# Expert weights in 16 KB pieces, and VectorE transposes that bring items to their order

## The chip, the core and the metric

The kernel runs on one core of a Trainium2 chip. The core has five engines with an instruction stream each: TensorE (PE in the profile; its weight loads are PEld), VectorE (DVE), ScalarE (ACT), GpSimd (POOL) and SyncE (SP). They share an SBUF of 128 partitions, an accumulation memory of eight banks (PSUM), and sixteen DMA engines that move data between DRAM and SBUF. Engines wait for each other by semaphores. The metric is the time of one launch on the device, in microseconds.

## The reference

One layer of an encoder: a token mixer, then a mixture of experts. The change touches only the second. Each of 512 tokens of 1024 features is sent to two of 32 experts of one of four groups:

```
for e in range(N_EXPERTS):
    he = silu(t @ w_gate[e]) * (t @ w_up[e])     # 1024 -> 512, twice
    y = y + combine[:, e:e+1] * (he @ w_down[e]) # 512 -> 1024
```

`combine` is zero except for a token's two experts, so the kernel computes an expert only for the tokens that chose it. All of it is float32. The weights of an expert are three matrices of 2 MB, those of all experts 201 MB.

## The kernel before

Six stages run one after another: the input projection, attention, the delta rule, the output projection with the routing (`route`), and the experts with the sums at the end (`experts`).

The work of `experts` is a list of items. An item is one expert with up to 32 of its tokens (SL = 32); an expert with more tokens has several items. For the inputs here there are 46 items for 32 experts. Three buffers hold the weights of three experts. SP issues the loads (`load_expert`, L1361 to L1372): the gate and up matrices of an expert, as soon as the expert three places earlier has had its last gate product (`s_gu`), and its down matrix, once that one's last down product is done (`s_down`). Each load is 2 MB on one DMA queue (q1 in the profile). As issued now a partition of the destination receives four runs of 4 KB.

An item goes through the engines so:

- DVE writes a selection matrix (L2029). PE multiplies it with the normed tokens (`gather`, L1884): 32 token rows in four strips of 32 partitions, one strip for each quarter of the features, psX. ACT copies psX to SBUF (L1988), PE transposes it in two halves (`transpose_x`, L1891), DVE copies the result to xT (L2035): features on partitions, tokens on columns.
- PE multiplies xT with gate and up (L1901), in the four strips again. ACT takes silu of one half (L1982), DVE multiplies with the other (L2032, `he`). PE transposes `he` (L1908), ACT copies it out (L1985, heT).
- PE multiplies heT with down (L1918). DVE copies the result out of PSUM to one of two halves of `y` (L2038). POOL stores that half to the DRAM tensor `rows` (L1958), waits until the store has landed, and counts `s_free`.

PE gathers the next item while ACT and DVE work on the present one, and transposes the next item's features between the two halves of the down product. DVE's copy to `y` waits for `s_free` (L2037), that is for the store of two items earlier; PE's down product waits for DVE's copy of the item before (L1912). The store's loop on POOL:

```
pool.wait_ge(s_yout, w + 1 + START)
pool.dma_start(dram["rows"][...], y[...]).then_inc(s_store, 16)
pool.wait_ge(s_store, w * 16 + 16)
pool.sem_inc(s_free, 1)
```

The last item's store is issued by ACT (L1995). Then POOL gathers each token's two rows by index (L1968), PE sums them with their weights (L1945), and DVE and ACT norm and add (L2051 to L2064).

Of the kernel before, what the change touches and what calls it, by code (L numbers as in the profile page):

```python
# [24 lines left out]
ACT = mybir.ActivationFunctionType  # L25
AX = mybir.AxisListType

P = 128
T = 512
D = 1024  # L30
TT = T // P
# [14 lines left out]
DE = 512  # L46
# [1313 lines left out]

def load_expert(sp, k, position, place, parts=(0, 1, 2)):  # L1361

    for i in parts:
        name, rows = (("w_gate", KC), ("w_up", KC), ("w_down", DE // P))[i]
        src = k.dram[name][expert_at(position)]
        at = (GATE_UP_AT[place], GATE_UP_AT[place] + SLOT, DOWN_AT[place])[i]
        if i == 2:
            src = src.rearrange("(c p) n -> p c n", p=P)
        else:
            src = src.rearrange("(c p two) n -> p c (two n)", p=P, two=2)  # L1370
            rows //= 2
        sp.dma_start(k.view(at, rows, SLOT // rows), src).then_inc(k.s_expert[place][i], 16)  # L1372

# [436 lines left out]
def experts(k):  # L1812
# [3 lines left out]
    nc, dram = k.nc, k.dram  # L1816
    h2 = k.view(M_H2, TT, D)
    sel = k.view(E_SEL, TT, SL)
    x, silu, he = k.view(E_X, XQ), k.view(E_SILU, HQ), k.view(E_HE, HQ)
    y = k.misc(2 * XQ)  # L1820
    xT = k.view(E_XT, XQ // P, NQ, SL)
    heT = k.misc(NQ, SL)
    gate_up = [k.view(at, 2, KC, DE) for at in GATE_UP_AT]
    down = [k.view(at, DE // P, D) for at in DOWN_AT]
    ROUNDS = NE // BUFFERS
    ident = k.const("ident")
    psX, psXT, psGU, psHT, psY = k.banks[0:5]
    quarters = [slice(q * SL, (q + 1) * SL) for q in range(NQ)]

    s_sel, s_x, s_xout = k.sem("s_sel"), k.sem("s_x"), k.sem("s_xout")  # L1830
    s_xT, s_xTout = k.sem("s_xT"), k.sem("s_xTout")
    s_gu, s_silu, s_he = k.sem("s_gu"), k.sem("s_silu"), k.sem("s_he")
    s_heT, s_heTout = k.sem("s_heT"), k.sem("s_heTout")
    s_down, s_yout, s_store = k.sem("s_down"), k.sem("s_yout"), k.sem("s_store")
    s_free = k.sem("s_free")
    s_last = k.sem("s_last")
# [21 lines left out]
    with nc.Block() as block:  # L1858
# [16 lines left out]
        @block.tensor  # L1875
        def _(pe):
            pe.sem_inc(s_down, START)
            pe.sem_inc(s_heT, START)

            def gather(start, end):  # L1880

                for t in range(start, end):
                    for q, strip in enumerate(quarters):
                        mm = pe.matmul(psX[strip, 0:XQ], sel[:, t, :], h2[:, t, q * XQ:(q + 1) * XQ],  # L1884
                                       start=(t == 0), stop=(t == TT - 1))
                if end == TT:
                    mm.then_inc(s_x, 1)

            def transpose_x():
                for c in range(XQ // P):  # L1890
                    mm = pe.transpose(psXT[:, c * P:(c + 1) * P], x[:, c:XQ:2], ident)  # L1891
                mm.then_inc(s_xT, 1)

            def tile(w, it, j):
                gate_there, up_there, down_there = k.s_expert[j]
                pe.wait_ge(gate_there, it * 16 + 16)
                pe.wait_ge(up_there, it * 16 + 16)
                pe.wait_ge(s_xTout, w + 1)
                for c in range(KC):
                    for q, strip in enumerate(quarters):  # L1900
                        mm = pe.matmul(psGU[strip, 0:2 * HQ], xT[:, c % (XQ // P), c // (XQ // P), :],  # L1901
                                       gate_up[j][:, :, c, q * HQ:(q + 1) * HQ],
                                       start=(c == 0), stop=(c == KC - 1))
                mm.then_inc(s_gu, 1)
                pe.wait_ge(s_sel, w + 2)
                gather(0, TT - 1)
                pe.wait_ge(s_he, w + 1 + START)
                pe.transpose(psHT[:, 0:P], he, ident).then_inc(s_heT, 1)  # L1908
                gather(TT - 1, TT)
                pe.wait_ge(down_there, it * 16 + 16)  # L1910
                pe.wait_ge(s_heTout, w + 1)
                pe.wait_ge(s_yout, w + START)  # L1912
                for c in range(DE // P):
                    if c == DE // P // 2:
                        pe.wait_ge(s_xout, w + 2)
                        transpose_x()
                    for q, strip in enumerate(quarters):
                        mm = pe.matmul(psY[strip, 0:XQ], heT[:, c, :], down[j][:, c, q * XQ:(q + 1) * XQ],  # L1918
                                       start=(c == 0), stop=(c == DE // P - 1))
                mm.then_inc(s_down, 1)  # L1920

            pe.wait_ge(s_sel, 1)
            gather(0, TT)
            pe.wait_ge(s_xout, 1)
            transpose_x()
            done = pe.alloc_register("tiles_done")
            pe.reg_mov(done, 0)

            def expert(e, it, j):
                tiles = pe.value_load(k.tiles[0:1, bass.ds(e, 1)], min_val=1, max_val=T // SL)  # L1930
                with pe.Fori(0, tiles) as _t:
                    tile(pe.snap(done, min_val=0, max_val=ITEMS_MAX), it, j)
                    pe.reg_add(done, done, 1)

            with pe.Fori(0, ROUNDS) as it:
                for j in range(BUFFERS):
                    expert(it * BUFFERS + j, it, j)
            for e in range(ROUNDS * BUFFERS, NE):
                expert(e, ROUNDS, e % BUFFERS)
            pe.wait_ge(s_diag, 2 * TT)  # L1940
            for t in range(TT):
                pe.wait_ge(s_gather[t], 32)
                for half in range(2):
                    for i in range(2):
                        mm = pe.matmul(k.banks[2 * t + half][:, :], diag[:, i, t, :],  # L1945
                                       picked[:, i, t, half * 512:(half + 1) * 512], start=(i == 0), stop=(i == 1))
                    mm.then_inc(s_sum, 1)
# [25 lines left out]
        def _(act):  # L1973
            total = tiles_of_all(act)
            there = act.alloc_register("y_last")
            act.reg_mov(there, XQ)
            act.wait_ge(s_x, 1)
            act.activation(x, psX[:, 0:XQ], ACT.Copy).then_inc(s_xout, 1)
            with act.Fori(0, total) as w:
                act.wait_ge(s_gu, w + 1)  # L1980
                act.wait_ge(s_he, w + START)
                act.activation(silu, psGU[:, 0:HQ], ACT.Silu).then_inc(s_silu, 1)  # L1982
                act.wait_ge(s_heT, w + 1 + START)
                act.wait_ge(s_down, w + START)
                act.activation(heT.rearrange("p a b -> p (a b)"), psHT[:, 0:P], ACT.Copy).then_inc(s_heTout, 1)  # L1985
                act.wait_ge(s_x, w + 2)
                act.wait_ge(s_xT, w + 1)
                act.activation(x, psX[:, 0:XQ], ACT.Copy).then_inc(s_xout, 1)  # L1988
                act.reg_mul(there, there, -1)
                act.reg_add(there, there, XQ)  # L1990

# [13 lines left out]
        @block.vector  # L2005
        def _(dve):
            dve.sem_inc(s_he, START)
            dve.sem_inc(s_free, 1 + START)
            here = dve.alloc_register("y_written")
            dve.reg_mov(here, 0)  # L2010
            dve.sem_inc(s_yout, START)
            def select(w):
# [3 lines left out]
                return (k.const("slots")[:, bass.ds(t, SL)].unsqueeze(1).to_broadcast([P, TT, SL]),  # L2016
                        k.place[:, :, bass.ds(e, 1)].to_broadcast([P, TT, SL]))

            total = tiles_of_all(dve)
            places, place = select(0)  # L2020
            dve.tensor_tensor(sel, places, place, ALU.is_equal).then_inc(s_sel, 1)  # L2021
            dve.wait_ge(s_xT, 1)
            dve.tensor_copy(xT.rearrange("p a b c -> p (a b c)"), psXT[:, 0:KC * SL]).then_inc(s_xTout, 1)
            k.rows_and_weights(dve, s_router)
            dve.sem_inc(s_weights, 1)
            with dve.Fori(0, total) as w:
                places, place = select(w + 1)
                dve.wait_ge(s_x, w + 1)
                dve.tensor_tensor(sel, places, place, ALU.is_equal).then_inc(s_sel, 1)  # L2029
                dve.wait_ge(s_silu, w + 1)  # L2030
                dve.wait_ge(s_heT, w + START)
                dve.tensor_tensor(he, silu, psGU[:, HQ:2 * HQ], ALU.mult).then_inc(s_he, 1)  # L2032
                dve.wait_ge(s_xT, w + 2)
                dve.wait_ge(s_gu, w + 1)
                dve.tensor_copy(xT.rearrange("p a b c -> p (a b c)"), psXT[:, 0:KC * SL]).then_inc(s_xTout, 1)  # L2035
                dve.wait_ge(s_down, w + 1 + START)
                dve.wait_ge(s_free, w + START)  # L2037
                dve.tensor_copy(y[:, bass.ds(dve.snap(here, min_val=0, max_val=XQ), XQ)],  # L2038
                                psY[:, 0:XQ]).then_inc(s_yout, 1)
                dve.reg_mul(here, here, -1)  # L2040
                dve.reg_add(here, here, XQ)
# [97 lines left out]
```

## Time and profile before

| | us |
|---|---|
| median of 3 runs | 1096.3 |
| lowest, highest | 1093.16, 1097.38 |
| profiled execution | 1093.06 |
| its span | 1091.5 |
| PE, PEld busy | 904.7 (83%), 573.4 (53%) |
| DVE, ACT, POOL busy | 429.7 (39%), 274.6 (25%), 177.7 (16%) |

The span runs from the first to the last instruction of the profiled execution; the device time of that execution is 1.6 us longer. A busy share over the whole span mixes six stages with different limits, so the views below are read by stretches of time. The experts take the stretch from about 564 us to the end. DMA shares are of sixteen engines; they can exceed 1 by a little, since packets overlap at their ends. A time of landing runs from a DMA's issue to its last byte.

### The profile page before, as it was taken

Reading aid. Unit: us, or ns where it says so; the run is one execution under the profiler, and the core shown is the slowest. Engines: PE = TensorE matmul, PEld = TensorE weight load, DVE = VectorE, ACT = ScalarE, POOL = GpSimd, SP = SyncE. Lnnn points to the kernel's source line nnn. Section 1 sums busy time; section 2 is a strip of 40 time slices with the busy share of each in tenths; the row PEclk is TensorE's granted clock in tenths of the full one; section 3 lists DMA queues with packets and bytes.
Section 4 is the critical chain, followed back from the end, with each engine's and each line's share of the span. In section 5 each row is a group of like instructions: output and inputs, shape, how many; then the busy total and the mean of one; then the engine's idle time right before and its main releaser. Section 6 shows DMA issues by size and latency. Waiting matters only on the chain. (4 is left out here: it accounts for less than half of the span.)

```text
span 1091.5 us, 29213 instructions
## 1 busy us (share of the span) xinstructions
PE 904.7 (83%) x12284; PEld 573.4 (53%) x12285; DVE 429.7 (39%) x866; ACT 274.6 (25%) x572; POOL 177.7 (16%) x157
## 2 busy tenths in 40 slices
PE   3699999976879999999839995897997588697846
PEld 0477777653569898844525552454554244353422
DVE  1588923888666777514441110111111111011114
ACT  2212121125733333312312221131221112122112
POOL 0433333323241131010000000000000000000011
PEclk9799999988999999999969997998998888799887
DMA  9735556100250000084466999999999999999955
GB/s 370 290 126 186 184 198 230 59 1 1 78 47 5 4 4 4 4 329 172 154 222 254 387 407 406 409 405 405 407 407 406 406 408 407 407 408 406 407 191 223
DMA packets 79097, 268.04 MB, mean 246 GB/s; under 512 B 13460, under 2 KB 13844, under 8 KB 75828
## 3 DMA queue, kind: packets, MB, share of 16 engines
q1 hardware_dynamic: 71264, 256.73, 61.1%
q0 software_dynamic: 7632, 10.17, 2.8%
q8 instruction: 55, 0.90, 0.4%
q10 hardware_dynamic: 132, 0.13, 0.0%
q14 instruction: 14, 0.11, 0.0%
HBM read 258.80 MB, written 8.14 MB: 245 GB/s over the span
## 5 line engine op out<-in xcount | busy, mean ns | idle before, releaser
L1901 PE MATMUL bank<-upper 128*32 128x256 f32 x2048 | 137.5, 429 | 64.8 <-DMA upper<-in_w_up 61.5
L405 PE MATMUL bank<-parts 128*128 128x512 f32 x672 | 159.9, 398 | 8.3 <-ACT upper L492 8.3
L405 PEld LDWEIGHTS bank<-parts 128*128 128x128 f32 x672 | 126.8, 190 | 42.2 <-ACT upper L492 8.7
L1901 PEld LDWEIGHTS bank<-upper 128*32 128x32 f32 x2048 | 72.2, 123 | 128.1 <-issue 89.3
L1884 PE MATMUL bank<-upper 128*32 128x256 f32 x1504 | 101.1, 388 | 5.4 <-DVE upper L2021 4.5
L1958 POOL DMA_DIRECT2D rows<-upper x45 | 31.3, 695 | 455.2 <-issue 257.9
L367 POOL TENSOR_TENSOR parts<-upper,parts 128x1024 fp32r<-128x1024 f32 x28 | 70.0, 2503 | 143.0 <-DVE parts L561 143.0
L1982 ACT ACTIVATE upper<-bank 128x128 f32<-128x128 f32 x46 | 12.7, 277 | 309.2 <-PE bank L1901 309.2
L2032 DVE TENSOR_TENSOR upper<-upper,bank 128x128 f32<-128x128 f32 x46 | 13.2, 288 | 180.6 <-ACT upper L1982 180.6
L1901 PE MATMUL bank<-lower,upper 128*32 128x256 f32 x896 | 58.5, 420 | 21.5 <-DMA lower<-in_w_up 15.5
L2035 DVE COPY upper<-bank 128x256 f32<-128x256 f32 x46 | 19.5, 425 | 131.8 <-PE bank L1891 131.8
L1918 PE MATMUL bank<-lower,upper 128*32 128x256 f32 x1056 | 70.7, 384 | 0.0
L994 PE MATMUL bank<-lower 64*64 64x64 f32 x1664 | 59.7, 223 | 7.0 <-DVE lower L1270 5.2
L1884 PEld LDWEIGHTS bank<-upper 128*32 128x32 f32 x1504 | 44.5, 111 | 36.6 <-DVE upper L2021 4.8
L994 PEld LDWEIGHTS bank<-lower 64*64 64x64 f32 x1664 | 54.2, 138 | 14.1 <-issue 6.9
L609 DVE SCALAR_TENSOR_TENSOR upper<-upper 128x512 f32<-128x512 f32 x48 | 60.2, 1255 | 1.7
L1528 PE MATMUL bank<-upper 128*128 128x512 f32 x128 | 57.7, 609 | 2.0 <-PEq L169 2.0
L1982 ACT ACT_TABLE_LOAD x46 | 59.0, 1283 | 0.8
L1901 PEld LDWEIGHTS bank<-lower,upper 128*32 128x32 f32 x896 | 31.2, 121 | 48.0 <-issue 32.0
L1918 PEld LDWEIGHTS bank<-lower,upper 128*32 128x32 f32 x1056 | 30.4, 109 | 23.3 <-issue 9.8
L2029 DVE TENSOR_TENSOR upper<-upper 128x128 f32 x46 | 13.5, 293 | 72.3 <-issue 72.3
L1528 PEld LDWEIGHTS bank<-upper 128*128 128x128 f32 x128 | 24.6, 195 | 32.2 <-issue 32.1
(292 smaller groups left out, 1149.5 us busy)
## 6 DMA issues: line engine op xcount, KB each, us to landing
lower<-in_w_down SPq DMA_DIRECT2D x22, 2048.0 KB, 24.7
upper<-in_w_up SPq DMA_DIRECT2D x21, 2048.0 KB, 24.7
upper<-in_w_gate SPq DMA_DIRECT2D x21, 2048.0 KB, 23.5
upper<-in_w_ada SPq DMA_DIRECT2D x12, 2048.0 KB, 11.1
lower<-in_w_gate SPq DMA_DIRECT2D x11, 2048.0 KB, 23.7
lower<-in_w_up SPq DMA_DIRECT2D x11, 2048.0 KB, 24.3
upper<-in_w_down SPq DMA_DIRECT2D x10, 2048.0 KB, 24.5
upper<-in_w_in SPq DMA_DIRECT2D x7, 2048.0 KB, 11.5
```

Source lines behind the costliest of these rows:

```text
L367: pool.tensor_tensor(w_low[f % 4], weights_of(f), w_high[f % 4], ALU.subtract).then_inc(k.s_split, 1)
L405: mm = pe.matmul(out, left, right[:, c, :], start=(c == 0 and i == 0), stop=(c == KC - 1 and i == 2))
L609: ins = dve.scalar_tensor_tensor(dst, src[:, t:t + T], w, dst, ALU.mult, ALU.add)
L994: mm = pe.matmul(bank[rows, h * CH:(h + 1) * CH], left[rows, h, :], right(rows, h, d), start=True, stop=True)
L1528: mm = pe.matmul(psY[t % 2][i][:, :], mixT[:, part * FC + c, t * P:(t + 1) * P], w_out[part][:, c, i * 512:(i + 1) * 512], start=(part == ...
L1884: mm = pe.matmul(psX[strip, 0:XQ], sel[:, t, :], h2[:, t, q * XQ:(q + 1) * XQ], start=(t == 0), stop=(t == TT - 1))
L1901: mm = pe.matmul(psGU[strip, 0:2 * HQ], xT[:, c % (XQ // P), c // (XQ // P), :], gate_up[j][:, :, c, q * HQ:(q + 1) * HQ], start=(c == 0), ...
L1918: mm = pe.matmul(psY[strip, 0:XQ], heT[:, c, :], down[j][:, c, q * XQ:(q + 1) * XQ], start=(c == 0), stop=(c == DE // P - 1))
L1958: pool.dma_start(dram["rows"][bass.ds(row, SL), :].rearrange("r (h n) -> h r n", h=NQ), y[:, bass.ds(pool.snap(here, min_val=0, max_val=XQ ...
L1982: act.activation(silu, psGU[:, 0:HQ], ACT.Silu).then_inc(s_silu, 1)
L2029: dve.tensor_tensor(sel, places, place, ALU.is_equal).then_inc(s_sel, 1)
L2035: dve.tensor_copy(xT.rearrange("p a b c -> p (a b c)"), psXT[:, 0:KC * SL]).then_inc(s_xTout, 1)
```

## The change

Two things change, and one follows from the other.

`load_expert` takes the source in another order. Partition p now receives rows 8p to 8p+7 of a gate or up matrix (4p to 4p+3 of a down matrix), 16 KB that lie together in DRAM. Before it was rows 2p and 2p+1 of each 256 (and row p of each 128 of the down matrix), four runs of 4 KB.

The items' features and inner values have to stand on the partitions in the same order. DVE's transpose works on blocks of 32 x 32; with a stepped column index it takes feature 8j + c of a quarter for block c, straight out of psX. So ACT's copy of psX, PE's transposes and DVE's copy of their result go, and one DVE transpose of 128 x 256 stands for them. For the inner values PE's transpose and ACT's copy go, and a DVE transpose of 128 x 128 with a step of 4 columns comes. Two banks of PSUM and the buffer x are no longer used.

```
-        if i == 2:
-            src = src.rearrange("(c p) n -> p c n", p=P)
-        else:
-            src = src.rearrange("(c p two) n -> p c (two n)", p=P, two=2)
-            rows //= 2
-        sp.dma_start(k.view(at, rows, SLOT // rows), src).then_inc(k.s_expert[place][i], 16)
+        sp.dma_start(k.view(at, rows, SLOT // rows), src.rearrange("(p c) n -> p c n", p=P)).then_inc(k.s_expert[place][i], 16)
...
 PE, an item
-                        mm = pe.matmul(psGU[strip, 0:2 * HQ], xT[:, c % (XQ // P), c // (XQ // P), :],
+                        mm = pe.matmul(psGU[strip, 0:2 * HQ], xT[:, c, :],
...
                 pe.wait_ge(s_sel, w + 2)
-                gather(0, TT - 1)
-                pe.wait_ge(s_he, w + 1 + START)
-                pe.transpose(psHT[:, 0:P], he, ident).then_inc(s_heT, 1)
-                gather(TT - 1, TT)
+                gather()
                 pe.wait_ge(down_there, it * 16 + 16)
-                pe.wait_ge(s_heTout, w + 1)
+                pe.wait_ge(s_heTout, w + 1 + START)
                 pe.wait_ge(s_yout, w + START)
                 for c in range(DE // P):
-                    if c == DE // P // 2:
-                        pe.wait_ge(s_xout, w + 2)
-                        transpose_x()
...
 ACT, an item
-                act.wait_ge(s_heT, w + 1 + START)
-                act.wait_ge(s_down, w + START)
-                act.activation(heT.rearrange("p a b -> p (a b)"), psHT[:, 0:P], ACT.Copy).then_inc(s_heTout, 1)
-                act.wait_ge(s_x, w + 2)
-                act.wait_ge(s_xT, w + 1)
-                act.activation(x, psX[:, 0:XQ], ACT.Copy).then_inc(s_xout, 1)
...
 DVE, an item
+            def transpose_x():
+                dve.transpose(xT, psX[:, 0:XQ].rearrange("p (j c) -> p c j", c=KC)).then_inc(s_xTout, 1)
...
-                dve.wait_ge(s_heT, w + START)
+                dve.wait_ge(s_heTout, w + START)
                 dve.tensor_tensor(he, silu, psGU[:, HQ:2 * HQ], ALU.mult).then_inc(s_he, 1)
-                dve.wait_ge(s_xT, w + 2)
+                dve.wait_ge(s_he, w + 1 + START)
+                dve.wait_ge(s_down, w + START)
+                dve.transpose(heT, he.rearrange("p (j c) -> p c j", c=DE // P)).then_inc(s_heTout, 1)
+                dve.wait_ge(s_x, w + 2)
                 dve.wait_ge(s_gu, w + 1)
-                dve.tensor_copy(xT.rearrange("p a b c -> p (a b c)"), psXT[:, 0:KC * SL]).then_inc(s_xTout, 1)
+                transpose_x()
                 dve.wait_ge(s_down, w + 1 + START)
                 dve.wait_ge(s_free, w + START)
                 dve.tensor_copy(y[...], psY[:, 0:XQ]).then_inc(s_yout, 1)
```

Where the instructions stand, in the loop over items. PE before, one item (L1901 gate and up product, L1884 gather, L1908 and L1891 transposes, L1918 down product):

```order
L1901 MATMUL bank<-lower,upper 32x256 x32
L1905 REGISTER_ALU
L1884 MATMUL bank<-upper 32x256 x12
L1908 MATMUL bank<-upper 128x128
L1884 MATMUL bank<-upper 32x256 x4
L1918 MATMUL bank<-lower,upper 32x256 x8
L1891 MATMUL bank<-upper 128x128 x2
L1918 MATMUL bank<-lower,upper 32x256 x8
```

PE now (L1889 gate and up product, L1878 gather, L1900 down product):

```order
L1886 REGISTER_ALU
L1889 MATMUL bank<-lower,upper 32x256 x32
L1893 REGISTER_ALU
L1878 MATMUL bank<-upper 32x256 x16
L1900 MATMUL bank<-lower,upper 32x256 x16
L1913 ISA
```

The transposes have left PE's stream; the gather and the down product each stand in one piece.

DVE before, one item (L2029 selection, L2032 `he`, L2035 the copy to xT, L2038 the copy to `y`):

```order
L2029 TENSOR_TENSOR upper<-upper 128x128
L2032 TENSOR_TENSOR upper<-upper,bank 128x128
L2033 REGISTER_ALU
L2035 COPY upper<-bank 128x256
L2038 ISA
L2038 COPY upper<-bank 128x256
```

DVE now (L2006 selection, L2009 `he`, L2012 and L1994 transposes, L2018 the copy to `y`):

```order
L2006 TENSOR_TENSOR upper<-upper 128x128
L2009 TENSOR_TENSOR upper<-upper,bank 128x128
L2010 REGISTER_ALU
L2012 STREAM_TRANSPOSE upper<-upper 128x128
L1994 STREAM_TRANSPOSE upper<-bank 128x256
L2018 ISA
L2018 COPY upper<-bank 128x256
```

The transpose of the inner values has come in behind `he`, and the transpose of the features has taken the place of the copy to xT, ahead of the copy to `y`.

SP before, in the loop over experts, the gate and up loads of two experts (a row's shape is partitions x runs x elements):

```order
L1372 DMA upper<-in_w_gate 128x4x1024
L1372 DMA upper<-in_w_up 128x4x1024
L1865 TENSOR_LOAD upper
L1865 ISA x2
L1372 DMA lower<-in_w_gate 128x4x1024
L1372 DMA lower<-in_w_up 128x4x1024
```

SP now, the same place:

```order
L1368 DMA upper<-in_w_gate 128x4096
L1368 DMA upper<-in_w_up 128x4096
L1860 TENSOR_LOAD upper
L1860 ISA x2
L1368 DMA lower<-in_w_gate 128x4096
L1368 DMA lower<-in_w_up 128x4096
```

The loads stand in the same order behind the same waits; a partition's 4096 elements are one run in place of four.

## Rows read from the trace of the kernel before

**Rows 1.** Windows: width, PE, PEld, DVE, ACT, POOL busy, PEclk, DMA share, GB/s.

```profile
920.00:960.00 40.00, 30.14 (x393) 14.76 (x389) 3.58 (x10) 6.66 (x12) 1.38 (x2) 0.79 1.03 407
960.00:1000.00 40.00, 33.51 (x540) 18.05 (x534) 6.44 (x18) 8.88 (x16) 3.44 (x5) 0.98 1.03 407
```

**Rows 2.** The chain of waits, two stretches: start, us, what.

```profile
845.38 25.36 DMA upper<-in_w_up
870.97 5.78 PE bank L1901 x64
892.84 25.56 DMA upper<-in_w_up
...
1067.94 16.59 PE bank L1945 x32
```

**Rows 3.** DMA view, 612 to 1046 us: queue, packets, MB, share of 16 engines.

```profile
q1 hardware_dynamic: 43087, 171.14, 99.0%
q0 software_dynamic: 5773, 5.34, 3.7%
```

**Rows 4.** DMA view, 10 to 25 us, the conditioning weights in 8 KB pieces.

```profile
q1 hardware_dynamic: 824, 6.36, 101.5%
```

**Rows 5.** DMA view, 489.0 to 490.4, then to 491.8 us.

```profile
q1 hardware_dynamic: 134, 0.55, 98.3%
q8 instruction: 1, 0.02, 4.8%
...
q1 hardware_dynamic: 140, 0.57, 102.4%
```

**Rows 6.** POOL's timeline: start, us, line, operation [idle before <-releaser].

```profile
590.90 0.73 POOL L1958 DMA_DIRECT2D rows<-upper  x1 [8.94 <-issue]
597.36 0.69 POOL L1958 DMA_DIRECT2D rows<-upper  x1 [5.73 <-DVE upper L2038]
...
642.18 0.69 POOL L1958 DMA_DIRECT2D rows<-upper  x1 [8.13 <-issue]
651.16 0.69 POOL L1958 DMA_DIRECT2D rows<-upper  x1 [8.30 <-issue]
```

**Rows 7.** Tile rows (item outputs in DRAM): who waited, and landing times.

```profile
  POOL rows L1958: 208.5, 25
DMA to landing us min/median/max: 4.1/7.1/9.6
```

**Rows 8.** DMA view, 637.2 to 640.1 us, one store between the weights.

```profile
q1 hardware_dynamic: 261, 1.01, 89.7%
q0 software_dynamic: 144, 0.13, 13.8%
```

**Rows 9.** DVE's waits, 560 to 1062 us: us, times, longest.

```profile
DVE upper L2038 <- PE bank L1918: 33.6, 46, 0.7
```

**Rows 10.** DMA view, 581 to 1052 us, first store to last.

```profile
q1 hardware_dynamic: 45432, 180.42, 96.4%
q0 software_dynamic: 6480, 5.97, 3.9%
```

**Rows 11.** PE's timeline of one item, 704 to 712 us.

```profile
703.97 3.63 PE L1901 MATMUL bank<-lower,upper 128*32 128x256 f32 x64
707.42 1.48 PE L1884 MATMUL bank<-upper 128*32 128x256 f32 x24
709.57 1.07 PE L1918 MATMUL bank<-lower,upper 128*32 128x256 f32 x16
710.58 0.51 PE L1891 MATMUL bank<-upper 128*128 128x128 f32 x2
711.90 0.61 PE L1901 MATMUL bank<-lower,upper 128*32 128x256 f32 x8
```

**Rows 12.** DVE's groups by shape: count | busy, mean ns | idle before.

```profile
L1278 DVE STREAM_TRANSPOSE upper<-bank 128x256 f32<-128x256 f32 x32 | 13.6, 439 | 8.5 <-PE bank L994 8.3
L1261 DVE STREAM_TRANSPOSE lower<-lower 128x512 f32<-128x512 f32 x4 | 2.8, 705 | 0.1
```

More of the change, by code:

```diff
@@ L1818, in experts @@
     sel = k.view(E_SEL, TT, SL)
-    x, silu, he = k.view(E_X, XQ), k.view(E_SILU, HQ), k.view(E_HE, HQ)
+    silu, he = k.view(E_SILU, HQ), k.view(E_HE, HQ)
     y = k.misc(2 * XQ)
-    xT = k.view(E_XT, XQ // P, NQ, SL)
-    heT = k.misc(NQ, SL)
+    xT = k.view(E_XT, KC, SL)
+    heT = k.misc(DE // P, SL)
     gate_up = [k.view(at, 2, KC, DE) for at in GATE_UP_AT]
@@ L1826, in experts @@
     ident = k.const("ident")
-    psX, psXT, psGU, psHT, psY = k.banks[0:5]
+    psX, psGU, psY = k.banks[0:3]
     quarters = [slice(q * SL, (q + 1) * SL) for q in range(NQ)]
-    s_sel, s_x, s_xout = k.sem("s_sel"), k.sem("s_x"), k.sem("s_xout")
-    s_xT, s_xTout = k.sem("s_xT"), k.sem("s_xTout")
+    s_sel, s_x, s_xTout = k.sem("s_sel"), k.sem("s_x"), k.sem("s_xTout")
     s_gu, s_silu, s_he = k.sem("s_gu"), k.sem("s_silu"), k.sem("s_he")
-    s_heT, s_heTout = k.sem("s_heT"), k.sem("s_heTout")
+    s_heTout = k.sem("s_heTout")
     s_down, s_yout, s_store = k.sem("s_down"), k.sem("s_yout"), k.sem("s_store")
@@ L1877, in _, with gather @@
             pe.sem_inc(s_down, START)
-            pe.sem_inc(s_heT, START)
-            def gather(start, end):
-                for t in range(start, end):
+            def gather():
+                for t in range(TT):
                     for q, strip in enumerate(quarters):
@@ L1885, in gather @@
                                        start=(t == 0), stop=(t == TT - 1))
[L1886 to L1892, printed above, removed]
+                mm.then_inc(s_x, 1)
             def tile(w, it, j):
@@ L1922, in _ @@
             pe.wait_ge(s_sel, 1)
-            gather(0, TT)
-            pe.wait_ge(s_xout, 1)
-            transpose_x()
+            gather()
             done = pe.alloc_register("tiles_done")
@@ L1976, in _ @@
             act.reg_mov(there, XQ)
-            act.wait_ge(s_x, 1)
-            act.activation(x, psX[:, 0:XQ], ACT.Copy).then_inc(s_xout, 1)
             with act.Fori(0, total) as w:
@@ L1982, in _ @@
                 act.activation(silu, psGU[:, 0:HQ], ACT.Silu).then_inc(s_silu, 1)
-                act.wait_ge(s_heT, w + 1 + START)
-                act.wait_ge(s_down, w + START)
-                act.activation(heT.rearrange("p a b -> p (a b)"), psHT[:, 0:P], ACT.Copy).then_inc(s_heTout, 1)
-                act.wait_ge(s_x, w + 2)
-                act.wait_ge(s_xT, w + 1)
-                act.activation(x, psX[:, 0:XQ], ACT.Copy).then_inc(s_xout, 1)
                 act.reg_mul(there, there, -1)
@@ L2007, in _ @@
             dve.sem_inc(s_he, START)
+            dve.sem_inc(s_heTout, START)
             dve.sem_inc(s_free, 1 + START)
@@ L2021, in _ @@
             dve.tensor_tensor(sel, places, place, ALU.is_equal).then_inc(s_sel, 1)
-            dve.wait_ge(s_xT, 1)
-            dve.tensor_copy(xT.rearrange("p a b c -> p (a b c)"), psXT[:, 0:KC * SL]).then_inc(s_xTout, 1)
+            dve.wait_ge(s_x, 1)
+            transpose_x()
             k.rows_and_weights(dve, s_router)
@@ L2030, in _ @@
                 dve.wait_ge(s_silu, w + 1)
-                dve.wait_ge(s_heT, w + START)
+                dve.wait_ge(s_heTout, w + START)
                 dve.tensor_tensor(he, silu, psGU[:, HQ:2 * HQ], ALU.mult).then_inc(s_he, 1)
-                dve.wait_ge(s_xT, w + 2)
+                dve.wait_ge(s_he, w + 1 + START)
+                dve.wait_ge(s_down, w + START)
+                dve.transpose(heT, he.rearrange("p (j c) -> p c j", c=DE // P)).then_inc(s_heTout, 1)
+                dve.wait_ge(s_x, w + 2)
                 dve.wait_ge(s_gu, w + 1)
-                dve.tensor_copy(xT.rearrange("p a b c -> p (a b c)"), psXT[:, 0:KC * SL]).then_inc(s_xTout, 1)
+                transpose_x()
                 dve.wait_ge(s_down, w + 1 + START)
```

## The prediction

> **What bounds the kernel now.** I read the windows view first, for the expert stage. In each of the ten windows of 40 us from 640 to 1040 us the DMA share stands at 1.03 of sixteen engines with 405 to 407 GB/s; PE is busy for 30 and 34 us in the two that are shown [rows 1]. Then the chain of waits: between 840 and 900 us it is the landing of one up matrix after another, 25 us each since five or so loads of 2 MB are under way, with a PE piece of some 6 us between [rows 2]. So in this stretch the weights' transfer sets the time, and PE work that falls away there is worth nothing. After the last weights there is a tail of some 40 us (the last item, the indirect gather, 16.6 us of sums in TensorE [rows 2]), which the change hardly touches.
>
> One more chain runs beside it and has little slack. For each item, POOL issues one store of 128 KB to the DRAM tensor rows (L1958), waits until it has landed, and only then goes on. Issues that follow each other at once stand 8.98 us apart under full weight traffic (642.18 and 651.16), and 6.46 us where the weights' queue had run empty (590.90 and 597.36) [rows 6]. The landing itself takes 7.1 us in the median and 4.1 at best, and of the 45 stores 25 waited for the one before [rows 7]. Today that costs nothing: DVE's copy of the item's result (L2038), which needs the store of two items earlier, never waited over 0.7 us, and then for PE [rows 9].
>
> **The change, part by part.** *16 KB pieces, the gain.* The weights' queue (q1) holds sixteen engines for 99.0% of 434 us and moves 171.14 MB, 41,782 pieces of 4 KB [rows 3]: 0.990 x 16 x 434 / 41,782 = 164.5 ns a piece. The 8 KB pieces of the conditioning weights take 1.015 x 16 x 15 us / 776 = 314 ns [rows 4]. A piece thus costs some 15 ns and 149.4 ns for each 4 KB. On that line 16 KB take 613 ns against 658 for four pieces, 6.9% less. If nothing more came beyond 8 KB it would be 628 ns, 4.6% less. I take the line, since it goes through both rows, and keep 4.6% as the lower bound. Were the weights still the bound, the stretch of some 440 us, in which q1 has 99.0 of 102.7 parts, would shorten by 29 us (20 by the lower bound).
>
> The Trainium skill, DMA: Bandwidth & Descriptors, "Why small descriptors are slow (HBM only)", puts a fixed overhead of about 3 cycles on every packet, beside one cycle for 32 bytes. By that rule 16 KB would save 1.7%, about 7 us; the trace has 4.6% between 4 and 8 KB, where the rule has 1.1%, so the measurement is used.
>
> *16 KB pieces, the cost.* A store and the weights share the sixteen engines. One store brings 144 packets on its own queue q0 [rows 8], nine for each engine. Landing in 7.1 us instead of 4.1 [rows 7] says that they wait 3.0 us for weights. If an engine alternates, one weight packet between two of the store's, nine turns cost 9 x 164.5 ns = 1.5 us; the other 1.5 us are weights already under way ahead of the first packet. That one packet keeps its engine to the end, however long, is seen at 489 us: a single 16 KB packet of the instruction queue took 4.8% of 16 x 1.4 us, 1.08 us, and q1's share fell from 102.4 to 98.3%, 0.92 us: almost all of it, so hardly a weight packet ran on that engine meanwhile [rows 5].
>
> With packets of 613 ns the nine turns cost 4.0 us more. The 1.5 us ahead are bounded by no growth (what is under way is counted in bytes) and by growth as the packets (counted in packets: 1.5 x 613/164.5 = 5.6, 4.1 us more). I take 0.4 us: a store whose own packets need well under 2 us takes 4.1 us to land in an empty queue [rows 7], so memory's delay is what such prefetch covers, and the same delay asks for the same bytes. The period of chained stores then goes from 8.9 (the mean of such pairs; one is [rows 6]) to 13.3 us; its bounds are 8.9 (if turns go by bytes) and 17.0.
>
> The Trainium skill, same page, "Queues, rings and completion order", says that each DMA engine goes round-robin between queues at packet granularity. By that rule the period is 13.3; by turns of equal bytes it would stay at 8.9. The trace's 3.0 us fit the rule at 4 KB; no run here shows it at 16 KB.
>
> *What a period of 13.3 us does.* There are 46 items for 32 experts, 45 of them stored by POOL. From the first store to the landing of the last, 581 to 1052 us, pass 471 us. In them q1 has 96.4% and q0 3.9% [rows 10]; at the saturated sum of 102.7% [rows 3] weights flow for 100.3/102.7 x 471 = 460 us, 442 by q1's part. With the new pieces 442 x 0.931 + 18 = 430 us. While they flow, 430/13.3 = 32.3 stores fit. The other 12.7 go while the weights stand still, for no buffer comes free when PE is held by DVE's copy and that by POOL; each then takes 6.46 us, 82 us together. The stage takes 512 us in place of 471: 41 us more. At a period of 17.0 it is 25.3 stores and 19.7 x 6.46 = 127, or 86 us more; at 12, a turn or two fewer, 18 us more. It breaks even near 11.1.
>
> *Transposes.* PE drops a transpose of 128x128 (L1908) and two more (L1891, 0.51 us [rows 11]) with the gaps at them. An item whose weights are there takes 7.93 us from gate matmul to gate matmul (703.97 to 711.90 [rows 11]) and will take about 7.1. ACT loses two copies. DVE exchanges a copy for a transpose of 128x256 out of PSUM, 0.44 us as the same form takes in an earlier stage, and gains one of 128x128, about 0.3 us on the line from there to 0.70 for 128x512 [rows 12]; both of those read contiguous columns, here the step is 32 and 16 bytes. Bounds: that price, or four times it, 1.8 and 1.2 us. Cover: the inner values' transpose has the gather on PE, 24 of whose 32 matmuls take 1.48 us; the features' one has the down product, which took 1.07 us twice [rows 11]. Behind the features' transpose DVE's copy and then the next selection wait, which have the 3.6 us of the next gate product. At the upper price PE would wait some 2 us in an item, still under 13.3. So nothing on the path, apart from 1 us less at the first and last item together. SP issues the same loads in the same places.
>
> Sum: the profiled execution took 1093.06 us, 1.6 more than its span, which stay; 1093.06 + 41 - 1 = 1133 us. The median of the runs is 1096.3, 3.2 above it, so the forecast for a median is 1136.
>
> **The rivals.** *The store does not notice the pieces* (turns by bytes, or store packets let through first). For it: it moves few bytes, 5.3 of 176 MB, and only the 4 KB case is in the trace. Against: the 16 KB packet that kept its engine [rows 5]. Then the weights stay the bound: 24 us between the two prices, 1 us at the ends, 1093 - 25 = 1068, or 1071 as a median (1064 to 1077).
>
> *The waiting ahead grows by packets too*: the same mechanism at its upper end, 1093 + 85 = 1178, 1181 as a median; 4.1 us for an empty store speak against it, the steady 3.0 us neither way. I hold it inside the likeliest case, as its upper end.
>
> *The pieces are cut into 4 KB again on the way.* Then no price changes and only the ends gain: 1092, 1095 as a median. Against it: the 8 KB rows, 776 pieces uncut [rows 4].
>
> *A transpose with such a step costs many times the contiguous one.* It would have to exceed some 7 us to matter: an expert's 6.3 MB take 15.5 us at 407 GB/s, its one item 7.9 us of PE. Nothing in the rows comes near. It is left out.
>
> **How the numbers follow.** Slower by the stores 0.79, with its own range 1112 to 1185 (periods from 12 to 17); faster by the weights 0.15; no change 0.06, by cut pieces or a period near 11, where gain and loss cancel. Within 0.5% is about what a measurement of this kernel can tell from no change. The range from 1095 to 1185 leaves out the faster case and little of the slower.
>
> **What would show it.** Right: q1's pieces near 613 ns; stores' landing near 11.5 us in the median and POOL's issues 13 us apart, in long unbroken runs; DVE's result copy waiting for the store, microseconds at a time; windows in which the DMA share falls well below 1, where today there is none between 612 and 1046 us; PE's waits naming DVE in place of the up matrices. Wrong: landing still near 7 us with a DMA share of 1.03 to the end, about 25 us earlier. If the landing is near 11.5 and the time still falls, the step that failed is the one from the store's period to the stage; if pieces take over 640 ns, the gain.

## The result, and the profile after

| | before | after |
|---|---|---|
| median, us | 1096.7 (4 runs, 1093.16 to 1097.38) | 1115.1 (4 runs, 1112.75 to 1121.12) |
| profiled execution, its span, us | 1093.06, 1091.5 | 1116.84, 1115.2 |

The changed kernel is slower: the ratio of the times is 1.0153, with a 95% interval from 1.0124 to 1.0183, or 18 us more in the medians. The forecast was 1136 us, 40 more. The direction and the chain of waits were as forecast, the size was not.

The page of the profile after: busy time of each engine, and the chain that ended last, by engine and by line.

```profile
PE 876.2 (79%) x12144; PEld 564.3 (51%) x12145; DVE 446.5 (40%) x912; ACT 244.0 (22%) x479; POOL 177.7 (16%) x157
...
DMA 38%; issue 4%; POOLq 3%; PE 2%; DVE 1%; DVEq 0%; POOL 0%; ACT 0%; ACTq 0%
DMA rows<-upper 38%; POOLq L1936 2%; PE bank L1925 1%; POOLq L1935 1%; PE bank L1878 1%; DMA lower<-rows,upper 0%; POOLq L1939 0%; PE bank L1900 0%; POOLq L1937 0%; POOLq L1938 0%; DVE lower L2044 0%; DVEq L1988 0%; DVEq L1987 0%; POOL lower L1948 0%; POOLq L1940 0%
```

The chain is no longer made of up matrices [rows 2] but of the landings of the items' outputs, `rows<-upper`: 38% of the span for stores of 128 KB each. The chain of waits between 860 and 900 us (start, us, what), of which the pieces over 10 us that begin in it stand here:

```profile
862.15 10.35 DMA rows<-upper
...
874.27 10.42 DMA rows<-upper
...
886.46 10.30 DMA rows<-upper
...
898.55 10.59 DMA rows<-upper
```

One store follows the other with 1.8 us of POOL's bookkeeping between. The windows view (columns as in [rows 1]) shows what that does to the weights:

```profile
680.00:720.00 40.00, 27.52 (x412) 14.56 (x416) 6.22 (x18) 5.96 (x7) 2.23 (x4) 0.88 1.01 424
720.00:760.00 40.00, 31.75 (x548) 17.34 (x544) 7.77 (x21) 6.24 (x8) 2.75 (x4) 0.95 0.77 301
760.00:800.00 40.00, 28.61 (x460) 15.20 (x452) 5.78 (x16) 4.68 (x6) 2.07 (x3) 0.91 0.95 399
800.00:840.00 40.00, 32.25 (x552) 18.20 (x548) 8.25 (x23) 7.80 (x10) 3.44 (x5) 0.96 0.79 320
```

While the sixteen engines are full they move 424 GB/s, 4% more than the 407 before. But they are not full all the time: the share falls to 0.77 and 0.79, where before no window from 640 to 1040 us was below 1.03. The weights arrive faster and then stand still, because no buffer comes free. SP's loads wait for PE, which is late (waits of SP: us in total, times, longest; after, then before):

```profile
SPq L1368 <- PE bank L1889: 235.9, 29, 37.5
...
SPq L1372 <- PE bank L1901: 119.3, 23, 19.0
```

Both rows are the wait for an expert's gate and up product. Before, PE in turn waited for weights [rows 2]; here it waits for DVE, as is seen below. POOL's timeline of after has both cases, stores beside the weights and, from 740 us, stores while the weights' queue ran empty (q1 holds 37.1% of the engines from 740.7 to 746.3 us):

```profile
740.60 0.69 POOL L1938 DMA_DIRECT2D rows<-upper  x1 [11.67 <-issue]
746.98 0.69 POOL L1938 DMA_DIRECT2D rows<-upper  x1 [5.69 <-issue]
752.73 0.69 POOL L1938 DMA_DIRECT2D rows<-upper  x1 [5.06 <-issue]
...
862.15 0.69 POOL L1938 DMA_DIRECT2D rows<-upper  x1 [11.84 <-issue]
874.27 0.69 POOL L1938 DMA_DIRECT2D rows<-upper  x1 [11.43 <-issue]
886.46 0.69 POOL L1938 DMA_DIRECT2D rows<-upper  x1 [11.50 <-issue]
```

Issues stand 12.1 and 12.2 us apart beside the weights (8.98 before [rows 6]), 6.4 and 5.8 where the queue ran empty. Of the 44 intervals between POOL's 45 stores, 35 are long (12.4 us in the mean, from 11.2 to 13.3), eight short (6.0 us), and one took 10.0. In the tile view of the stores, the landing went from 7.1 to 10.4 us in the median, while the best case hardly moved, 4.1 to 3.9 [rows 7], and the view names a store as what POOL waited for only 7 times, where it was 25 before.

```profile
  POOL rows L1938: 43.7, 7
...
DMA to landing us min/median/max: 3.9/10.4/11.5
```

That small first number must not mislead: in the timeline above POOL's waits of 11 us stand as "issue". What they cost is read from those who wait behind them, DVE and PE (waits from 560 to 1085 us: us in total, times, longest):

```profile
DVE upper L2018 <- POOLq L1943: 226.0, 35, 8.5
...
PE bank L1878 <- DVE upper L2006: 132.7, 36, 6.0
```

DVE's copy to `y` (L2018) waits for `s_free` 35 times, 6.5 us each. Before it never waited for a store [rows 9]. DVE takes its instructions in order, so the next selection (L2006) stands behind that copy, and PE's gather (L1878) waits for the selection. One item in the timeline (start, us, engine and line):

```profile
872.77 0.42 DVE L2018 COPY upper<-bank 128x256 f32 x1 [6.49 <-POOLq L1943]
...
874.75 0.29 DVE L2006 TENSOR_TENSOR upper<-upper 128x128 f32 x1 [1.56 <-issue]
...
875.10 3.64 PE L1878 MATMUL bank<-upper 128*32 128x256 f32 x32 [3.25 <-DVE upper L2006]
```

**Where the 23.7 us between the two spans lie.** From POOL's first issue to the landing of its last store pass 496.4 us after (584.8 to 1081.2) and 469.4 before (581.0 to 1050.4, as that store landed 6.0 us behind its issue at 1044.36; the prediction took 1052 for its end): 27.0 more. The first issue comes 3.8 us later. What follows the last landing is 7.1 us shorter: the last item's work now lies beside stores that are still waiting, so ACT's store of that item follows 0.3 us behind the last landing (1081.49), where it came 6.5 us behind before (1056.84).

### The profile page after: what moved, and what is told of

The parts are those of the page before. It is cut to its first block and busy times, and to the rows that moved or that the text cites. A ratio compares the mean times of both kernels' runs of the same rounds, so it can differ in the third digit from the quotient of the medians.

```text
span 1115.2 us, 28794 instructions
## 1 busy us (share of the span) xinstructions
PE 876.2 (79%) x12144; PEld 564.3 (51%) x12145; DVE 446.5 (40%) x912; ACT 244.0 (22%) x479; POOL 177.7 (16%) x157
## 5 line engine op out<-in xcount | busy, mean ns | idle before, releaser
L1878 PE MATMUL bank<-upper 128*32 128x256 f32 x1504 | 123.7, 486 | 137.3 <-DVE upper L2006 132.7
L405 PE MATMUL bank<-parts 128*128 128x512 f32 x672 | 160.3, 398 | 10.3 <-DVE parts L587 10.3
L1878 PEld LDWEIGHTS bank<-upper 128*32 128x32 f32 x1504 | 54.7, 134 | 197.1 <-DVE upper L2006 150.0
L1889 PE MATMUL bank<-upper 128*32 128x256 f32 x2048 | 116.7, 380 | 0.0
L2018 DVE COPY upper<-bank 128x256 f32 x46 | 19.5, 425 | 241.4 <-POOLq L1943 226.0
L1889 PEld LDWEIGHTS bank<-upper 128*32 128x32 f32 x2048 | 65.1, 110 | 47.8 <-issue 7.5
L1900 PE MATMUL bank<-lower,upper 128*32 128x256 f32 x1056 | 68.0, 401 | 0.0
L1994 DVE STREAM_TRANSPOSE upper<-bank 128x256 f32<-128x256 f32 x47 | 21.1, 450 | 92.4 <-PE bank L1878 92.4
L1889 PE MATMUL bank<-lower,upper 128*32 128x256 f32 x896 | 51.2, 380 | 3.0 <-issue 2.3
L1900 PEld LDWEIGHTS bank<-lower,upper 128*32 128x32 f32 x1056 | 36.7, 120 | 29.2 <-issue 9.9
L2006 DVE TENSOR_TENSOR upper<-upper 128x128 f32 x46 | 13.4, 292 | 72.5 <-issue 72.5
L1889 PEld LDWEIGHTS bank<-lower,upper 128*32 128x32 f32 x896 | 28.4, 110 | 25.4 <-issue 7.0
## 6 DMA issues: line engine op xcount, KB each, us to landing
lower<-in_w_down SPq DMA_DIRECT2D x22, 2048.0 KB, 22.5
```

Of the source, the lines that this page charges most:

```text
L405: mm = pe.matmul(out, left, right[:, c, :], start=(c == 0 and i == 0), stop=(c == KC - 1 and i == 2))
L1889: mm = pe.matmul(psGU[strip, 0:2 * HQ], xT[:, c, :], gate_up[j][:, :, c, q * HQ:(q + 1) * HQ], start=(c == 0), stop=(c == KC - 1))
L1994: dve.transpose(xT, psX[:, 0:XQ].rearrange("p (j c) -> p c j", c=KC)).then_inc(s_xTout, 1)
```

## What a store's landing is made of

The forecast gave each store nine turns on sixteen engines. The DMA view of the store issued at 862.15 us tells more. Until 866.1 us, 4.0 us behind the issue, it has moved one packet; the store before the change, issued at 642.18 us, showed its first at 646.2 us, also 4.0 behind. So the longer pieces add nothing ahead of it. Then its packets spread over some 6 us (2.8 before; the store of [rows 8] is alike). From 866.1 to 872.4 us of after:

```profile
DMA packets 321, 2.62 MB, mean 416 GB/s; under 512 B 137, under 2 KB 137, under 8 KB 169
...
q0 software_dynamic: 143, 0.13, 6.3%
```

Only 169 - 137 = 32 packets lie between 2 and 8 KB, the 32 packets of 4 KB that are the store's 128 KB. The other 112 of its 144 are under 512 B. Two neighbouring slices of 0.77 us of after, the length of one 16 KB piece and one 4 KB packet (0.613 + 0.160 us), from 867.55 to 868.32 and to 869.10 us:

```profile
DMA packets 40, 0.34 MB, mean 447 GB/s; under 512 B 16, under 2 KB 16, under 8 KB 20
q0 software_dynamic: 20, 0.02, 6.6%
...
DMA packets 33, 0.30 MB, mean 378 GB/s; under 512 B 12, under 2 KB 12, under 8 KB 16
q0 software_dynamic: 16, 0.02, 6.2%
```

Take the packets under 512 B from those under 8 KB: four remain in each slice, 20 - 16 and 16 - 12. The weights' own packets are 16 KB or a few bytes, so four is what the store moves of its 32 packets in one turn. The slice of 0.32 us of before, one 4 KB weight piece and one packet of the store (648.12 to 648.44 us), has four as well:

```profile
DMA packets 33, 0.14 MB, mean 422 GB/s; under 512 B 0, under 2 KB 0, under 8 KB 33
q0 software_dynamic: 4, 0.02, 12.5%
```

Four packets of 160 ns in 320 ns are 2 of 16 engines, 12.5%, as the row says. So a store's data goes over four engines, eight packets on each, and each packet follows one piece of the weights (the trace does not name the engines; that there are four is read from the four packets a turn). Worked out: 4.0 + 8 x (0.613 + 0.160) = 10.2 us after (10.4 measured), 4.0 + 8 x (0.1645 + 0.160) = 6.6 before (7.1).

The trace's records of single packets show that this holds for all stores beside weights, and not for these two alone. In the order of their starts the 32 packets come in eight groups of four, in the median 0.32 us apart beside 4 KB pieces (before, 44 stores), 0.47 beside 8 KB (e3 below, 45) and 0.77 beside 16 KB (after, 39): one piece and 0.160 us each time. In the median, too, the first packet shows 4.0 us behind the issue before and 3.9 after, and the last 4 KB packet ends 6.6 and 9.6 us behind it.

The Trainium skill, DMA: Bandwidth & Descriptors, "Why a DMA increments its semaphore by 16 and not by 1", says that a DMA takes the largest number of engines up to 16 that divides the slowest dimension of both sides. The store's view is `"r (h n) -> h r n"` with four strips outermost, and its other side has 128 partitions outermost; by that rule the store has four engines, and the trace agrees with its four packets a turn.

## The experiments

The theory: a store's landing follows the length of the weights' pieces, the chained stores then hold DVE and PE, and that costs more than faster weights and fewer transposes bring. The rivals: the new DVE transposes or the changed order cost the time; the store's landing follows bytes in flight, not pieces. Runs e1 to e4 stand beside one kernel before (1098.9 us, median of 17 runs, 1092.76 to 1104.48), e5 and e6 beside another (1098.5 us, 7 runs, 1096.53 to 1101.97).

**e1: the pieces alone.** The kernel before with the loads of after; PE's transposes stay.

```
-        if i == 2: ... else: ...
+        src = src.rearrange("(p c) n -> p c n", p=P)
```

> The kernel before, with the weights loaded as in the changed kernel (16 KB pieces, partition p holds rows 8p to 8p+7) and nothing else changed; the features then stand in another order than the weights' rows, so the output is another one, with the same work. Theory (stores wait a turn of 16 KB each time): the store lands in 10.4 us instead of 7.1, chained stores come every 12.3 us, DVE's copy waits for them, and the time is that of the changed kernel, 1112 to 1120 us, 15 to 23 above before. Rival (the transposes on DVE lengthen an item, the pieces only help): weights 6.9% faster and nothing against it, about 1070 us.

Measured: 1122.1 us (1120.64 to 1122.84), ratio 1.0214 (1.0164 to 1.0264). POOL's timeline of e1:

```profile
641.49 0.69 POOL L1954 DMA_DIRECT2D rows<-upper  x1 [11.43 <-issue]
653.76 0.69 POOL L1954 DMA_DIRECT2D rows<-upper  x1 [11.59 <-issue]
665.90 0.69 POOL L1954 DMA_DIRECT2D rows<-upper  x1 [11.45 <-issue]
```

The period is 12.2 us, and DVE's copy waits 34 times for the store, 159 us in all. No new transpose is in this kernel, and it is no faster than after, 2 us above the range expected. So the pieces alone cost all of the loss and more: some 23 us.

**e2: the transposes alone, pieces of 4 KB.** After, each matrix in four loads with a run of 4 KB for each partition. PE's waits go up to 64 for a matrix.

```
+        for part in range(4):
+            h = slice(part * (rows // 4), (part + 1) * (rows // 4))
+            sp.dma_start(k.view(...)[:, h, :], src.rearrange("(p c) n -> p c n", p=P)[:, h, :])...
```

> The changed kernel with each matrix loaded in four loads, each one 4 KB run for every partition: the transposes and the order of rows stay, only the pieces are 4 KB again. Theory: the store lands in 7.1 us, DVE's copy never waits for it, the weights are the bound at 407 GB/s as before, 1091 to 1097 us. Rival (transposes lengthen an item): 1112 to 1118 us, as the changed kernel.

Measured: 1093.3 us (1088.33 to 1096.17), ratio 0.9954 (0.9929 to 0.998), as expected. Tile view of the stores in e2:

```profile
  POOL rows L1941: 221.7, 27
...
DMA to landing us min/median/max: 4.5/7.1/9.7
```

These are the numbers of before [rows 7]. The same weights in the same new order, cut to 4 KB, and the loss is gone; what is left is a gain of 0.2 to 0.7%. The transposes may bring it, but e2 differs from the kernel before in the order of its loads too, so this is not shown. This takes the first rival away, and any story of the order of rows in DRAM.

**e3: pieces of 8 KB.** As e2 with two loads for a matrix.

> The changed kernel with each matrix in two loads, pieces of 8 KB. Theory, with the turns as the changed kernel's trace shows them (seven or eight a store, none more ahead of the first packet): landing 7.1 + 7.3 x 0.15 = 8.2 us, chained period 10.0 us, pieces of 314 ns; the stage holds 440 us of weights and 45 stores at 10.0 us just fit beside them, so the weights stay the bound, 4.6% faster: 1072 to 1082 us. With nine turns and a wait ahead that grows, as the prediction had it, landing 8.6 us and period 10.4: 3 us more. If pieces don't matter to the store: landing 7.1 us, 1072 to 1076. Transposes as the cause: 1112 to 1118.

Measured: 1081.1 us (1080.65 to 1086.91), ratio 0.9847 (0.9807 to 0.9887). POOL's timeline of e3:

```profile
644.89 0.69 POOL L1941 DMA_DIRECT2D rows<-upper  x1 [9.22 <-issue]
654.89 0.69 POOL L1941 DMA_DIRECT2D rows<-upper  x1 [9.31 <-issue]
```

Its DMA view, 640 to 720 us:

```profile
q1 hardware_dynamic: 4436, 32.31, 97.7%
q0 software_dynamic: 1151, 1.06, 4.0%
```

The landing is 8.1 us (expected 8.2), the period 10.0, on the good side of the break-even of 11.1 that the prediction worked out. DVE waits for a store 18 times, 80 us in all, but the sixteen engines stay full, at 417 GB/s. Of the three sizes the middle one is best: more than half of the gain in rate (407, 417, 424 GB/s) for a third of the longer landing. This version is faster than both kernels.

**e4: 16 KB, two stores in flight.** An item's surplus rows are overwritten by the next item's store, so the stores have to land in order, and that is why POOL waits for each. In e4 every item has 32 rows of its own, for the 46 items of these inputs, and the order is free. POOL issues two, each with its own semaphore, then waits for both.

```
-            with pool.Fori(0, total - 1) as w:
+            with pool.Fori(0, total - 1, 2) as w:
+                for i in range(2):
...
+                    pool.dma_start(..., y[:, i * XQ:(i + 1) * XQ]).then_inc(s_store2[i], 16)
+                for i in range(2):
+                    pool.wait_ge(s_store2[i], w * 8 + 16)
+                    pool.sem_inc(s_free, 1)
```

> The changed kernel, 16 KB pieces, with two stores in flight: every item has 32 rows of its own in DRAM (so that stores need no order), POOL issues the stores of two items and then waits for both. Written for the 46 items of these inputs, and POOL stores the last item too. Theory: a store still lands in 10 us or somewhat more, since it still takes turns with 16 KB packets, but two share the time, so a pair takes 13 to 17 us, 7 to 8.5 an item; the weights are the bound again at 424 GB/s: 1066 to 1076 us. Rival (something else in the changed kernel, not the wait for the landing): no gain, 1108 to 1118 us.

Measured: 1077.0 us (1072.85 to 1080.63), ratio 0.9798 (0.9758 to 0.9838), 1 above the range expected. The tile view of the stores in e4:

```profile
DMA to landing us min/median/max: 4.0/10.4/14.6
```

DVE's waits in e4:

```profile
DVE upper L2011 <- POOLq L1942: 28.8, 7, 5.4
```

The landing is as long as in after, 10.4 us; only its place in the chain has changed. DVE's wait falls from 226 to 29 us, q1 holds 97.0% of the engines from 612 to 1030 us (91.7% in after, 612 to 1060 us), and the time falls by 38 us. So the long landing does no harm by itself, nor do 16 KB pieces or transposes: the wait for one landing before the next store does.

**e5: the same store over all engines.** After, with POOL's store written as one run over 128 partitions. The same 128 KB go to the same 32 rows.

```
-   dram["rows"][bass.ds(row, SL), :].rearrange("r (h n) -> h r n", h=NQ)
+   dram["rows"][bass.ds(row, SL), :].rearrange("r (h n) -> (r h) n", h=NQ)
```

> The changed kernel, 16 KB pieces, with the same 128 KB of an item stored to the same 32 rows, but as one run over all 128 partitions in place of four strips, so that it can be spread over sixteen engines and not four, with fewer packets in a row on any one of them; the words of a row then stand in another order, so the sums at the end are over other words. Theory (each turn waits for one 16 KB packet): with two data packets and the last one on an engine in place of eight and one, the store lands in 5.5 to 7 us, period 7.5 to 9, and the weights are the bound again: 1068 to 1078 us. Rival (a store waits in proportion to its bytes, or to its 144 packets): landing stays near 10.4 us and the time near 1115.

Measured: 1067.9 us (1065.59 to 1068.33), ratio 0.9714 (0.9689 to 0.974), at the low end of the expectation. The tile view of the stores in e5:

```profile
DMA to landing us min/median/max: 2.0/6.4/9.6
```

Its DMA view in a slice of 0.78 us of one store (653.37 to 654.15 us):

```profile
DMA packets 34, 0.33 MB, mean 420 GB/s; under 512 B 2, under 2 KB 2, under 8 KB 18
q0 software_dynamic: 18, 0.07, 20.7%
```

In one turn now 16 packets of 4 KB pass (18 - 2), not four; a store has 48 packets instead of 144. The landing falls from 10.4 to 6.4 us with the same bytes beside the same 16 KB pieces, which kills the rival by bytes. Two data packets on an engine in place of eight are six turns fewer, by the working above 6 x 0.773 = 4.6 us; the landing fell by 4.0. The store also has 96 small packets fewer, and e5 does not part the two. POOL's issues stand 8.5 us apart (649.20 and 657.66), DVE never waits for a store, and from 612 to 1020 us the engines move 429 GB/s, stores included, on a DMA share of 1.01. This is the gain that the change has in it once the store is out of its way. The output has its words in another order; a version whose summing at the end reads that order was not tried.

**e6: 8 KB and two stores in flight.** The loads of e3 in e4.

> 8 KB pieces with two stores in flight, items in 32 rows of their own, for the 46 items of these inputs. Theory: neither store nor item binds, the weights do, at 417 GB/s where 16 KB give 424: some 4 us more than 16 KB with two stores in flight, if that has none of the store's wait left: 1074 to 1084 us. If it still has some, the two are equal, 1073 to 1080.

Measured: 1085.5 us (1084.13 to 1088.98), ratio 0.9891 (0.986 to 0.9922), 1.5 above the range. DVE no longer waits for a store, yet nothing is gained over e3, whose weights were already the bound. Whether the 4 us between e3 and e6 are from the kernels or from the two sets of runs is not settled.

## Why the prediction was right in its direction and wrong in its size

- *The bound before, and the slack of the store chain*: right. The chain of stores took over where the prediction put it, and DVE's copy, then PE's gather behind the selection, wait.
- *16 KB pieces take 613 ns*: right. From 640 to 720 us of after, the DMA view has 33.10 MB on q1, 2020 pieces, at 97.9% of sixteen engines: 0.979 x 16 x 80 us / 2020 = 620 ns, with small packets counted in. The Trainium skill, DMA: Bandwidth & Descriptors, "Why small descriptors are slow (HBM only)", has some 3 cycles for each packet; an estimate by it is a saving of 1.7% for 16 KB over 4 KB. The trace shows about 6% (658 to 620 ns for 16 KB).

```profile
q1 hardware_dynamic: 2270, 33.10, 97.9%
q0 software_dynamic: 864, 0.80, 3.0%
```

- *The store waits a turn for each of its packets*: right in kind, shown by e1, e2, e3 and e5. The landing follows the piece: 7.1, 8.1 and 10.4 us at 4, 8 and 16 KB.
- *A landing of 11.5 us and a period of 13.3*: **this is the step that failed**, the term for the store's period. Nine turns of 448 ns were to add 4.0 us, and a longer wait ahead of the first packet 0.4. Measured: 3.3 us in all. The first packet comes no later behind the issue than before, so the 0.4 did not come. The data has eight packets on an engine, with seven turns between the first and the last: 3.1 us by seven, 3.6 by eight. The ninth packet in the count of 144/16 carries no data. The period came to 12.4 us, not 13.3. The split of the 3.0 us that a store waits beside 4 KB pieces, half ahead of the first packet and half in the turns, was wrong too: in an empty queue the first packet shows 1.3 us behind the issue (the store of 1077.30 us), beside the weights 4.0, so 2.7 of the 3.0 lie ahead.
- *Stores beside standing weights take 6.46 us*: 6.0 measured, the second term that was too large. The row it came from was misread: it names DVE's copy (L2038), and not the landing, as what POOL waited for [rows 6]; the store of 590.90 us had landed after 4.2 us.
- *From the period to the stage*: right in its rule. With the two measured sizes the same working gives 430/12.4 = 34.7 stores beside the weights and 10.3 x 6.0 = 62 us, 492 us for 471: 21 more, or 22.5 against the 469.4 that the stores really took before. The profiled spans show 23.7, the medians 18. The period alone takes the 41 us of the forecast to 26 (10.3 x 6.46 = 67 us), the shorter stores take the other 5: near a break-even of 11.1, 0.9 us of period, 7% of it, is over a third of the loss. The prediction's own side line, 18 us at a period of 12, met the medians by luck: with its 6.46 the measured period gives 26.
- *Transposes hidden, 1 us in all*: the two took 0.45 and 0.42 us (0.44 and 0.3 forecast; the second, with its step of 16 bytes, is some 0.1 us dearer). That they cost no time holds: e2, which has them, is 2 to 8 us faster than the kernel before by its interval. How much of that is theirs was not tested.

```profile
L1994 DVE STREAM_TRANSPOSE upper<-bank 128x256 f32<-128x256 f32 x47 | 21.1, 450 | 92.4 <-PE bank L1878 92.4
...
L2012 DVE STREAM_TRANSPOSE upper<-upper 128x128 f32<-128x128 f32 x46 | 19.3, 420 | 1.6
```

- *The rivals*: the store that does not notice the pieces falls with e3 and after; pieces cut on the way with the 620 ns; the waiting ahead that grows by packets with the first packet at 4.0 us.

## What to carry to other kernels

Before the pieces of a large stream are made longer, look for small transfers beside it that something waits for one after another: each of their packets may wait for one piece, as here, so the price is the packets on their busiest engine times the growth of a piece, once for each transfer in the chain. Count those packets by the slice of one turn in the DMA view, not by dividing their number by sixteen. Then make the small transfer wide (e5, 47 us faster than after) or let two be under way (e4, 38 us) before the stream is touched, and try the middle size (e3, 34 us).

## What was not expected of the hardware

A store whose outermost dimension is 4 moved its 32 packets of 4 KB over four engines, four in each turn, and brought 144 packets in all; written as one run over 128 partitions it moved 16 in a turn and brought 48. In an empty queue, the best case of each run, it landed in 2.0 us instead of 3.9, and beside 16 KB pieces in 6.4 instead of 10.4.
